# Hybrid trunk on one core: recurrent projections of 512 tokens moved beside the last expert gathers, norm rows loaded a stage ahead

### What does this kernel compute?

```python
# layer 0: x, ctx += gate * mixer_ab(...);     then x, ctx += gate * peer_ffn(...)
# layer 1: x += gate * mixer_rglru(x, ctx);    then x += gate * peer_ffn(...)
def mixer_rglru(h, hc, ...):                   # h: 512 x 1024, hc: 256 x 1024, normed and modulated
    z, zc = h @ w_in, hc @ w_in                # 1024 x 2560
    gate, xr = z[..., :1280], z[..., 1280:];   xr_c = zc[..., 1280:]
    xr, xr_c = centred_dwconv(xr), centred_dwconv(xr_c)
    # per direction: sigmoid gates, then a scan over ctx and, from its end state, over the latents
    return (gelu(gate) * (forward + backward)) @ w_out
def peer_ffn(h, ...):                          # blocks of 128 tokens
    # product keys choose 16 of 16384 experts in each of 8 heads: 128 experts for a token
    act = gelu(einsum('td,ted->te', tb, u_tab[eidx])) * gate
    return einsum('te,ted->td', act, v_tab[eidx])
```

### What does the change do?

The context and the first two latent tiles (512 tokens) are normalised, transposed and projected through all 20 blocks inside the last two tiles of the layer 0 expert stage: after slot 80 of the fifth tile for the norm, from slot 94 on for the blocks, one matmul of 512 columns a slot for `x` (two of 256 a slot for `g`). Their weights are loaded there for it, and the recurrent stage loads the same 20 blocks again for its own 256 tokens. Those results wait in the memory of the expert query weights, for which the sixth tile's choices are all made inside the fifth. The PSUM for it comes from the expert sum, which has one buffer in place of two, emptied after the second slot of the next tile. The three norm rows of each expert stage are loaded in the stage ahead, and the root for the first tile is taken before the other tiles' squares. The recurrent stage loads its output weights half by half into other memory.

```diff
-        vv = m.sb("vv", [P, NT, AW])
+        vv = rows[:].rearrange("p (t c) -> p t c", c=AW)
...
+                sp.wait_ge(gm_done, NT)
+                load_rows(sp, io, mod_dram, rows, rows_in, 0, stream(0))
...
+ETILES = 4
+ELAT = ETILES * P - CTX
+class Early:
+    NLOADS = 5
+    def __init__(self, m):
+        self.space = m.sb("space", [P, 2 * KEYS * HEADS * (DC + 1)])
+        n = 0
+        self.hT = self.space[:, n : n + DC * ETILES * P].rearrange("p (c t) -> p c t", c=DC)
+        n += DC * ETILES * P
+        self.xs = self.space[:, n : n + D].rearrange("p (b d) -> p b d", b=1)
+        n += D
+        self.raw = self.space[:, n : n + RB * RAWW].rearrange("p (b t) -> p b t", b=RB)
+        n += RB * RAWW
+        self.G = self.space[:, n : n + RB * SEQ].rearrange("p (b t) -> p b t", b=RB)
+        self.scol, self.bcol, self.gcol = m.sb("scol", [P, 2, DC]), m.sb("bcol", [P, 2, DC]), m.sb("gcol", [P, DC])
+    def load(self, sp, io, mod_dram, sem):
+        for s in range(2):
+            sp.dma_start(self.scol[:, s, :], mod_dram[s, 1, 1].rearrange("(c p) -> p c", p=P), allow_slow_non_contiguous=True).then_inc(sem, 16)
+            sp.dma_start(self.bcol[:, s, :], mod_dram[s, 1, 0].rearrange("(c p) -> p c", p=P), allow_slow_non_contiguous=True).then_inc(sem, 16)
+        sp.dma_start(self.gcol[:], io["norm1_gT"]).then_inc(sem, 16)
...
+    def shift(self, nc, act, out, src, s, c):
+        return nc.scalar.activation(
+            out, src, ACT.Identity, bias=self.bcol[:, s, c : c + 1], scale=self.scol[:, s, c : c + 1]
+        )
...
+def load_rows(sp, io, mod_dram, rows, rows_in, layer, s):
+    for n, src in enumerate((io["norm2_g"][layer], mod_dram[s, layer, 4], mod_dram[s, layer, 3])):
+        sp.dma_start(rows[:, n * D : (n + 1) * D], src.partition_broadcast(P)).then_inc(rows_in, 16)
...
+            wq = early.space[:, 0 : 2 * KEYS * HEADS * DC].rearrange("p (c n) -> p c n", c=DC)
...
+            psA = m.ps("psA", [P, 2, 512])
...
-        psY = m.ps("psY", [P, 2, NTILE, PART])
...
+        psY = m.ps("psY", [P, NTILE, PART])
...
+            if early is not None and j == M - 2:
+                return [((j + 1, i), at) for i, at in ((2 * hd - 1, 0), (2 * hd, 6)) if 0 <= i < HEADS]
             return [((j + 1, hd), 4)] if j + 1 < M else []
+        E0 = (M - 2) * SLOTS
+        NORM_AT, BLOCK_AT = 80, 94
...
+        def early_block(s):
+            s -= BLOCK_AT
+            if 0 <= s < DC * RB:
+                return s // DC, s % DC, 1
+            s -= DC * RB
+            if 0 <= s < DC // 2 * RB:
+                return RB + s // (DC // 2), s % (DC // 2) * 2, 2
+            return None
+        def early_ends(n):
+            return BLOCK_AT + DC * (n + 1) if n < RB else BLOCK_AT + DC * RB + DC // 2 * (n - RB + 1)
...
-                sp.dma_start(tmp[:], io["norm2_g"][layer].partition_broadcast(P)).then_inc(const_in, 16)
-                sp.dma_start(A[:], mod_dram[s0, layer, 4].partition_broadcast(P)).then_inc(const_in, 16)
-                sp.dma_start(B[:], mod_dram[s0, layer, 3].partition_broadcast(P)).then_inc(const_in, 16)
...
+                if early is not None:
+                    early.load(sp, io, mod_dram, ecol_in)
...
+                if early is not None:
+                    for n in range(2 * RB):
+                        if n >= 2:
+                            sp.wait_ge(eblock, n - 1)
+                        src = io["rg_w_inT"][n + RB if n < RB else n - RB].rearrange("p (k n) -> p k n", k=DC)
+                        sp.dma_start(EW[:, n % 2, :, :], src).then_inc(ew_in[n % 2], 16)
+                    sp.wait_ge(eblock, 2 * RB)
...
-                for t in range(M):
-                    if t >= RING:
-                        act.wait_ge(sq_done, t - RING + 1)
+                for a, b in ((0, 1), (1, M)):
+                    for t in range(a, b):
+                        nc.scalar.activation(
+                            UV[:, t % RING, 0:D], X[:, T0 + t, :], ACT.Square, accum_out=ss[:, t : t + 1]
+                        ).then_inc(sq_done, 1)
+                    act.wait_ge(sq_done, b)
                     nc.scalar.activation(
-                        UV[:, t % RING, 0:D], X[:, T0 + t, :], ACT.Square, accum_out=ss[:, t : t + 1]
-                    ).then_inc(sq_done, 1)
-                act.wait_ge(sq_done, M)
-                nc.scalar.activation(rstd[:], ss[:], ACT.Sqrt, bias=eps[:, 0:1], scale=1.0 / D).then_inc(std_ready, 1)
+                        rstd[:, a:b], ss[:, a:b], ACT.Sqrt, bias=eps[:, 0:1], scale=1.0 / D
+                    ).then_inc(std_ready, 1)
...
+                def early_act(s):
+                    if NORM_AT - 12 <= s < NORM_AT - 12 + 2 * ETILES and s % 2 == 0:
+                        t = (s - NORM_AT + 12) // 2
+                        if t == 0:
+                            act.wait_ge(x_done, 2 * ETILES)
+                            act.wait_ge(q_ready, NWORK)
+                            act.wait_ge(s_ready, NWORK)
+                        act.wait_ge(esq_done, t)
+                        nc.scalar.activation(
+                            early.xs[:, 0, :], X[:, t, :], ACT.Square, accum_out=ess[:, t : t + 1]
+                        ).then_inc(esq_done, 1)
+                    if s == NORM_AT - 12 + 2 * ETILES:
+                        act.wait_ge(esq_done, ETILES)
+                        nc.scalar.activation(
+                            ess[:, ETILES:], ess[:, 0:ETILES], ACT.Sqrt, bias=eps[:, 0:1], scale=1.0 / D
+                        ).then_inc(estd_ready, 1)
+                    if NORM_AT + 2 <= s < NORM_AT + 2 + 3 * ETILES and (s - NORM_AT - 2) % 3 == 0:
+                        t = (s - NORM_AT - 2) // 3
+                        act.wait_ge(etr_ready, t + 1)
+                        for c in range(DC):
+                            ins = early.shift(
+                                nc, act, early.hT[:, c, t * P : (t + 1) * P], psT[:, c * P : (c + 1) * P], stream(t), c
+                            )
+                        ins.then_inc(ehT_ready, 1)
+                    for n in range(2 * RB):
+                        if s == early_ends(n) + 2:
+                            act.wait_ge(eblock, n + 1)
+                            if n < RB:
+                                act.wait_ge(epad, 1)
+                                nc.scalar.copy(early.raw[:, n, RAW_CTX : RAW_CTX + CTX], psA[:, n % 2, 0:CTX])
+                                nc.scalar.copy(
+                                    early.raw[:, n, RAW_LAT : RAW_LAT + ELAT], psA[:, n % 2, CTX : CTX + ELAT]
+                                ).then_inc(etaken, 1)
+                            else:
+                                nc.scalar.activation(
+                                    early.G[:, n - RB, 0:ELAT], psA[:, n % 2, 0:ELAT], ACT.Gelu_apprx_tanh
+                                ).then_inc(etaken, 1)
...
-                dve.wait_ge(const_in, 48)
+                def early_dve(s):
+                    if s == NORM_AT - 4:
+                        dve.wait_ge(ecol_in, 16 * early.NLOADS)
+                        early.scale(nc, st)
+                    if s == NORM_AT - 2:
+                        dve.wait_ge(estd_ready, 1)
+                        st.then(nc.vector.reciprocal(ess[:, ETILES:], ess[:, ETILES:]))
+                    if NORM_AT <= s < NORM_AT + 3 * ETILES and (s - NORM_AT) % 3 == 0:
+                        t = (s - NORM_AT) // 3
+                        if t:
+                            dve.wait_ge(etr_ready, t)
+                        nc.vector.tensor_scalar(
+                            early.xs[:, 0, :], X[:, t, :], ess[:, ETILES + t : ETILES + t + 1], None, ALU.mult
+                        ).then_inc(exs_ready, 1)
+                    if s == NORM_AT + 3 * ETILES:
+                        for a, b in ((0, RAW_CTX), (RAW_CTX + CTX, RAW_LAT), (RAW_LAT + SEQ, RAWW)):
+                            st.did(nc.vector.memset(early.raw[:, :, a:b], 0.0))
+                        st.settle()
+                        dve.sem_inc(epad, 1)
+                dve.wait_ge(rows_in, 48)
...
-                st.then(nc.vector.reciprocal(rstd[:], rstd[:]))
+                st.then(nc.vector.reciprocal(rstd[:, 0:1], rstd[:, 0:1]))
                 normalise(0)
+                dve.wait_ge(std_ready, 2)
+                st.then(nc.vector.reciprocal(rstd[:, 1:M], rstd[:, 1:M]))
                 normalise(1)
...
-                            if hd == 0 and k == 6 and j >= 1:
+                            if hd == 0 and k == 1 and j >= 1:
                                 add_tile(j - 1)
+                            if early is not None:
+                                early_dve(g - E0)
...
+                def early_pe(s):
+                    if NORM_AT <= s < NORM_AT + 3 * ETILES and (s - NORM_AT) % 3 == 0:
+                        t = (s - NORM_AT) // 3
+                        pe.wait_ge(exs_ready, t + 1)
+                        if t:
```

(145 more changed lines are left out.)

105 lines of the change are left out of this document (56 added, 49 removed).

### What did one profiled run look like?

The page is one execution under the profiler, slowest core; times in us unless marked ns, Lnnn a source line. Parts: engine busy times, 40 slices in busy tenths (PEclk is TensorE's granted clock), DMA queues, the critical chain, the costliest instruction groups (busy, mean ns, idle before and its releaser), DMA issues. The chain is left out here.

```text
span 4284.4 us, 44825 instructions
## 1 busy us (share of the span) xinstructions
PE 2830.9 (66%) x15696; PEld 1166.3 (27%) x15696; DVE 2595.0 (61%) x5783; ACT 1203.2 (28%) x3851; POOL 1586.5 (37%) x1324
## 2 busy tenths in 40 slices
PE   3698957766666666666655559866767666665554
PEld 0355533322222222222211125423333222222111
DVE  1227258876676676676664452554887666666444
ACT  0112133332222222222322232441333222222222
POOL 0000034444444444444444420331444444444443
PEclk8799978878877878888887779988888888788777
DMA  9510099999999999999999971115999999999998
GB/s 401 227 40 1 1 366 414 418 409 419 418 414 416 418 409 419 418 412 419 419 410 420 420 287 44 35 54 231 417 419 411 416 419 416 414 419 417 410 420 346
DMA packets 206482, 1465.34 MB, mean 342 GB/s; under 512 B 23632, under 2 KB 25936, under 8 KB 38704
## 3 DMA queue, kind: packets, MB, share of 16 engines
q0 software_dynamic: 184320, 1342.26, 76.0%
q1 hardware_dynamic: 21936, 120.22, 7.1%
HBM read 1460.19 MB, written 2.20 MB: 341 GB/s over the span
## 5 line engine op out<-in xcount | busy, mean ns | idle before, releaser
L1121 PE MATMUL peer_psY<-peer_UV,peer_diag 64*64 64x512 f32 x10240 | 1704.2, 795 | 1175.9 <-ACT peer_diag L851 1174.0
L794 POOL DMA_INDIRECT peer_UV<-in_peer_uv,peer_experts x1280 | 1502.0, 1173 | 2398.7 <-PE peer_psY L1121 1602.9
L1026 DVE CUSTOM_DVE_ANT_0 peer_UV<-peer_UV,peer_h 128x1024 f32<-128x1024 f32 x1280 | 1565.1, 1224 | 1006.6 <-DMA peer_UV<-in_peer_uv,peer_experts 1003.3
L1121 PEld LDWEIGHTS peer_psY<-peer_UV,peer_diag 64*64 64x64 f32 x10240 | 401.8, 163 | 2320.5 <-ACT peer_diag L851 1869.4
L833 ACT ACTIVATE peer_act_out<-peer_dots 128x2 f32<-128x2 f32 x640 | 130.4, 204 | 2095.9 <-DVE peer_dots L1026 2095.8
L851 ACT ACTIVATE peer_diag<-all_fold,peer_wgt 128x64 f32<-128x64 f32 x1280 | 375.4, 340 | 20.9
L1079 PEld LDWEIGHTS peer_psq<-peer_hT,peer_wq 128*128 128x128 f32 x2560 | 322.8, 209 | 114.5 <-issue 93.3
L1079 PE MATMUL peer_psq<-peer_hT,peer_wq 128*128 128x128 f32 x2560 | 338.0, 295 | 18.4 <-DMA peer_wq<-in_peer_wq 15.9
L841 ACT ACTIVATE peer_wgt<-peer_act_out,peer_gate 128x1 f32<-128x1 f32 x1280 | 307.0, 286 | 21.5 <-ACT peer_act_out L833 0.3
L1237 PE MATMUL rg_psG<-rg_hT,rg_late 128*128 128x512 f32 (+1 forms) x480 | 178.9, 530 | 2.5 <-PE rg_psG L1237 1.3
L1351 POOL TENSOR_TENSOR rg_big<-rg_big,rg_XC 128x772 f32<-128x772 f32 x20 | 40.6, 2032 | 223.4 <-ACT rg_big L1327 223.4
(11 more groups left out here) (186 smaller groups left out, 2254.3 us busy)
## 6 DMA issues: line engine op xcount, KB each, us to landing
mod_W<-in_mod_wT SPq DMA_DIRECT2D x24, 2048.0 KB, 23.3
peer_UV<-in_peer_uv,peer_experts POOLq DMA_INDIRECT x1280, 11.1
peer_wq<-in_peer_wq SPq DMA_DIRECT2D x2, 7168.0 KB, 27.6
rg_late<-in_rg_w_inT SPq DMA_DIRECT2D x20, 512.0 KB, 3.5
ab_WA<-in_ab_w_in SPq DMA_DIRECT2D x1, 4096.0 KB, 17.7
ab_WB<-in_ab_w_in SPq DMA_DIRECT2D x1, 4096.0 KB, 27.3
ab_WA<-in_ab_w_out SPq DMA_DIRECT2D x1, 4096.0 KB
rg_wg<-in_rg_gatesT SPq DMA_DIRECT2D x1, 2560.0 KB, 14.4
```

The lines of the kernel that those rows point to most:

```text
L794: pool.indirect_dma_start(UV[:, g % RING, :], None, uv_tab, bass.IndirectOffsetOnAxis(ap=experts[:, j % 2, s : s + 1], axis=0)).then_inc(u ...
L1026: nc.vector.tensor_tensor_reduce(UV[:, r, 0:D], UV[:, r, 0:D], h[:, j % 2, :], 1.0, 0.0, ALU.mult, ALU.add, dots[:, g % DOTS : g % DOTS + ...
L1121: ins = nc.tensor.matmul(psY[held, j % 2, i, :], diag[rows, g % DIAGS, :], UV[rows, g % RING, D + PART * c : D + PART * c + PART], start=( ...
```

### How long did it take before?

| | us |
|---|---|
| profiled execution, its time / its span | 4286.18 / 4284.4 |
| experts of layer 0: last matmul of the mixer before it added, to the last tile added | 542.2 to 2530.7 |
| recurrent stage: first instruction, to its last addition | 2531.7 to 2933.2 |
| experts of layer 1: from there to the end | 2933.2 to 4284.4 |
| weight block of the projections, 512 KB: issue to landing, median of 20 | 3.5 |
| big expert query weights, 7168 KB: issue to landing, median of 2 | 27.6 |
| gathers, 1280 in all: issue to landing, median | 11.1 |

### What was expected?

The prediction took gathers to bound the expert stages and TensorE, at first, the recurrent stage. From 4284 us it took 150, added 25 and 10, and took 10 for the starts: 4159 us, range 4128 to 4192.

### Faster or slower?

The edit saved 2.5% of the run time.

The kernel takes 4180.09 us, the median of four runs (4179.11 to 4181.05), against 4285.58 us for the kernel before beside it: a ratio of 0.9753, 95% interval 0.9736 to 0.977. The profiled execution spans 4179.3 us, 105.1 us less than before.

| | before, us | after, us | difference |
|---|---|---|---|
| experts of layer 0 | 542.2 to 2530.7: 1988.5 | 541.8 to 2546.8: 2005.0 | +16.5 |
| of it: from its first choice of experts to its end | 575.9 to 2530.7: 1954.8 | 568.9 to 2546.8: 1977.9 | +23.1 |
| recurrent stage | 2530.7 to 2933.2: 402.5 | 2546.8 to 2834.0: 287.2 | -115.3 |
| experts of layer 1, to the end | 1351.2 | 1345.3 | -5.9 |

The account below looks back on a forecast made before the run.

Parts of the forecast that it names:

- 150 us less in the recurrent stage: Recurrent stage: with 142 us of TensorE work gone, the stage falls from 402 to about 252 us.
- 25 us for the second load of the weights: First expert stage: loading the 20 blocks a second time, 10.5 MB at 420 GB/s, costs 25 us of gather time.
- some 10 us for waits: Beside the gathers: TensorE's waits on ScalarE, small column loads and the one PSUM buffer may cost some 10 us.
- 5 us from each start: Starts of the two expert stages: each gives about 5 us, of the 9.6 us that VectorE idles there.
- The way to a slower kernel: Weight blocks beside the gathers land after 27.6 us, TensorE waits 252 us, kernel about 4386 us; slower given 0.04.

### Why was the prediction right, and where its terms were off?

The forecast was faster, 4159 us, with 4128 to 4192 as range; the kernel takes 4180.09 us. The direction and the two main mechanisms were right: TensorE's work leaves the recurrent stage, and the bytes of the second weight load are paid beside the gathers. Two parts of the sum were off in opposite directions: the gain in the recurrent stage was put 35 us too high, the cost in the first expert stage 13 us too high. With the first error alone the kernel would have come out at some 4194 us, outside the range; that it fell inside is in part luck.

**The main cause: projections leave a stage that TensorE paces.** The recurrent stage falls from 402.5 to 287.2 us, by 115.3 us; the expert stages give some 10 us of that back, so that the span falls by 105.1 us. TensorE spends 76.7 us on projections there in place of 180.5. With the norm rows of the expert stages loaded by their own stage again and one root taken for all tiles, so that only the projections and what goes with them are moved, the kernel takes 4190.9 us in place of 4285.8: 94.9 us of the gain are the move's. By the trace 83.3 us of the stage's gain come before its first scans, and 16.6 us of these lie ahead of its first projection (12.8 us from the stage's start, 29.4 before, with six tiles to normalise in place of two and a wait for the norm rows); the distances between its groups of units give 31.8 us.

**The step "150 us less in the recurrent stage" failed; it is 115.** The prediction took it that TensorE would no longer set the pace there. It let 142 us of TensorE go, all matmuls of 512 columns, and kept 38.9 us of those of 256. But this profile shows each float32 matmul as two records: 20 blocks of eight matmuls are 320 records of 256 columns, not the 160 that the profile before lists for the ten context blocks, half of that work. So 103.8 us went, a block still takes 3.45 us, and TensorE still sets the pace up to the first scans: it is busy for 56.9 of 60 us there, and with seven of eight matmuls of these 20 blocks left out the first scans come 13.4 us earlier. The stage, from its first instruction to its last addition, was put at 252 us and takes 286.2 (2547.8 to 2834.0):

| part, us | forecast | after | with seven of eight matmuls of the 20 blocks out |
|---|---|---|---|
| start to the first scans | 54 | 72.6 | 59.2 |
| first to second group | 39 | 51.0 | 49.6 |
| second to third | 39 | 46.0 | 44.4 |
| third to fourth | 39 | 37.1 | 37.1 |
| scans of the last group | 27 | 27.8 | 27.8 |
| output | 52 to 56 | 51.7 | 52.5 |

Of the first 18.6 us too many, 13.4 go with these matmuls; the other 5.2 stay open. Of the next 12 us hardly any do: there the forecast took one distance, that of the third and fourth group (38.7 us before, between their last units), for all, where the first two distances were 67.4 and 61.0 us before. Between the first group's scans stand two convolutions of 4 us with waits of 4.6 and 3.6 us for their blocks, and TensorE's 6.05 us for a unit with its block holds the same distance. Putting the convolutions after the first group's scans alone gave 46.0 us, leaving out the block matmuls alone 49.6, both together 37.6 us, with the kernel at 4149.8 us. The 46.0 us from the second to the third group hardly yielded to any run (44.4 at the least); the trace puts five scans of the second group, with a sum and a product of the gate more, at 33.2 us (2671.40 to 2704.61) and those of the third at 24.7 us (2717.44 to 2742.12), 8.5 of the 8.9 us by which this distance exceeds the next. The fourth group does the same work as the second in 27.8 us: in four of the second's five units the scan over the context took 1.92 to 2.19 us in place of 0.69, each time while a product of GpSimd ran, and these four make up the 5.4 us. That is read from the trace and was not tried.

**The step "25 us for the second load of the weights" was right, "some 10 us for waits" was not.** From its first choice of experts to its end the first expert stage takes 23.1 us longer. With 18 of the 20 extra loads left out, 9.4 MB, the kernel takes 4158.5 us, 21.6 us less; at 420 GB/s these bytes are 22.5 us. TensorE's waits for the one PSUM buffer at five tile ends (23.0 us, and 24.3 us in that run) and the matmuls of the moved blocks (139.8 us) were still there, and the stage took 2.6 us longer than in the kernel before; the two loads left are 2.5 us of bytes. So the waits cost nothing that can be told from the 2.3 us by which this stage differs between runs that leave it alone (2002.7 to 2005.0 us). The Trainium skill, "DMA: Bandwidth & Descriptors", section "Issuing engines are not separate DMA queues", says that transfers started by different engines run on the same 16 DMA engines and interleave; by that, weights queued by SyncE take their bytes from gathers queued by GpSimd, and the trace agrees with 420 GB/s in 2300 to 2450 us before and after, with the weight blocks loaded beside the gathers only after.

**The step "5 us from each start" was about right.** The first choice comes 6.5 us earlier in the first expert stage (27.1 us after the last addition, 33.6 before), the second expert stage ends 5.9 us earlier, and with the norm rows and the root put back as they were the kernel takes 10.8 us more.

**The way to a slower kernel did not come.** It had a weight block land after 27.6 us beside the gathers, and TensorE wait for it. The 20 land after 7.8 to 13.8 us, median 8.0 (3.5 for the same blocks in the recurrent stage), and the trace shows no idle time of TensorE before the moved matmuls.

Sum of the parts: -0.4 before the first expert stage, -6.5 and +23.1 in it, -115.3, and -5.9: -105.0 us. The forecast had 35 us too much in the recurrent stage and 13 us too much cost in the first expert stage, and came out 21 us low.

### What carries over to other kernels?

Work of a full engine may be moved beside a stage bound by transfers, but count the bytes that it brings along: here they were nearly the whole price (20.5 of 23.1 us came back with 18 of 20 loads left out), and the engine time cost next to nothing. When matmuls are taken out of a group of the profile, count what one matmul of the program makes there, by the kernel's loops against the group's count, before subtracting. And a distance between two rounds of a pipeline holds only for rounds with the same work in them; where two engines hold it side by side, a run that takes one away shows only a part (1.4 and 5.0 us here), and both together show more than the sum (13.4 us).

### What did the runs show of the hardware that was not expected?

- A float32 matmul shows as two records: 20 blocks of eight matmuls are 320. At a granted clock of 0.96 (the level of 2.4 GHz) 16 records of 256 columns take 3.45 us, 0.216 us each: 0.43 us for a matmul of 256 columns.
- TensorE's granted clock rose where it got more to do: in 2300 to 2450 us from 0.75, busy for 84.8 us, to 0.95, busy for 118.6 us. The matmuls of the experts' sum were busy there for 177 ns a record before (84.8 us for 480) and for 145 ns after (64.0 us for 440), so part of the added work was paid by the faster clock.
- Waits of TensorE of up to 6.0 us at five tile ends, 24.3 us in all, lengthened by at most 2.6 us a stage whose gathers run at 414 GB/s on average through a ring of seven buffers.
- On VectorE a scan of 128x256 took 0.69 us, and 1.92 to 2.19 us while a product of GpSimd (128x772) ran beside it.
